# Loading the experts' down weights from GpSimd's queue in a mixture-of-experts layer

**Profile.** One profiled execution on the slowest core, in us unless ns is written; L12 is line 12 of the kernel. 1 busy time (PEld: TensorE's weight loads), 2 busy tenths in 40 slices (PEclk: granted clock), 3 DMA queues, 4 the chain that ended last, 5 costly groups with the idle time before them and its releaser, 6 DMA issues. The chain is left out here.

```text
span 1896.2 us, 22456 instructions
## 1 busy us (share of the span) xinstructions
PE 1622.8 (86%) x9429; PEld 1130.3 (60%) x9429; DVE 870.1 (46%) x1306; ACT 558.9 (29%) x955; POOL 192.5 (10%) x174
## 2 busy tenths in 40 slices
PE   4979888999999987877976887858799999999984
PEld 2756556887888755645754666647545555555541
DVE  5653644554355438685867666653611111111112
ACT  2312643443144323275453332222211111111110
POOL 0005001110011111200003122201000000000000
PEclk8988788999999999989988889879799999999997
DMA  9364002213431436201110000013279999999995
GB/s 374 146 255 159 1 26 64 89 38 107 135 108 32 119 107 122 89 1 46 46 45 0 2 2 2 2 45 136 93 278 415 419 418 418 418 406 411 415 407 206
DMA packets 120728, 312.98 MB, mean 165 GB/s; under 512 B 25776, under 2 KB 73904, under 8 KB 92848
## 3 DMA queue, kind: packets, MB, share of 16 engines
q1 hardware_dynamic: 102000, 235.33, 33.4%
q10 hardware_dynamic: 14016, 71.96, 9.3%
q0 software_dynamic: 4608, 4.21, 0.6%
HBM read 305.17 MB, written 18.87 MB: 171 GB/s over the span
## 5 line engine op out<-in xcount | busy, mean ns | idle before, releaser
L2322 PE MATMUL bank<-weight_ring,residual_T 128*64 128x512 f32 x768 | 230.3, 606 | 22.5 <-DMA weight_ring<-w_up_dram 8.5
L2322 PEld LDWEIGHTS bank<-weight_ring,residual_T 128*64 128x64 f32 x768 | 76.6, 139 | 148.7 <-issue 146.6
L2558 DVE TENSOR_TENSOR hidden<-hidden,bank 128x256 f32<-128x256 f32 x32 | 13.5, 422 | 300.2 <-ACT hidden L2620 300.2
L146 PE MATMUL bank<-mlp_hT_hi,w_mlp_hi 128*128 128x512 f32 x352 | 138.9, 394 | 9.0 <-DVE mlp_hT_lo L487 8.9
L350 DVE TENSOR_TENSOR w_mlp_lo<-weight_ring,w_mlp_hi 128x1024 fp32r<-128x1024 f32 (+1 forms) x60 | 79.8, 1332 | 129.1 <-ACT w_mlp_hi L343 129.1
L147 PE MATMUL bank<-mlp_hT_lo,w_mlp_hi 128*128 128x512 f32 x352 | 138.1, 392 | 0.0
L148 PE MATMUL bank<-mlp_hT_hi,w_mlp_lo 128*128 128x512 f32 x352 | 138.1, 392 | 0.0
L146 PE MATMUL bank<-hT_hi,w_hi 128*128 128x512 f32 (+2 forms) x272 | 117.3, 431 | 22.3 <-DVE w_lo L350 9.4
L350 DVE TENSOR_TENSOR w_lo<-weight_ring,w_hi 128x1024 fp32r<-128x1024 f32 x60 | 76.9, 1290 | 110.1 <-ACT w_hi L343 110.1
L2340 PE MATMUL bank<-expert_down,hidden 128*64 128x512 f32 x512 | 116.1, 593 | 0.5 <-ACT hidden L2624 0.5
L2322 PE MATMUL bank<-expert_up,residual_T 128*64 128x512 f32 x256 | 113.3, 596 | 0.0
(11 more groups left out here) (450 smaller groups left out, 3256.1 us busy)
## 6 DMA issues: line engine op xcount, KB each, us to landing
expert_down<-w_down_dram ACTq DMA_DIRECT2D x64, 1024.0 KB, 11.1
weight_ring<-w_gate_dram SPq DMA_DIRECT2D x48, 1024.0 KB, 8.4
weight_ring<-w_up_dram SPq DMA_DIRECT2D x48, 1024.0 KB, 18.1
weight_ring<-mod_w_dram SPq DMA_DIRECT2D x12, 2048.0 KB, 11.2
weight_ring<-w_in_dram SPq DMA_DIRECT2D x11, 2048.0 KB, 9.0
weight_ring<-ffn_up_dram SPq DMA_DIRECT2D x20, 1024.0 KB, 7.7
expert_up<-w_gate_dram SPq DMA_DIRECT2D x16, 1024.0 KB, 17.1
expert_up<-w_up_dram SPq DMA_DIRECT2D x16, 1024.0 KB, 21.9
```

The lines of the kernel that those rows point to most:

```text
L146: t.do.matmul(out, lhs[0], rhs[0], start=first, stop=False)
L2322: last = t.do.matmul(bank[half * CAP:(half + 1) * CAP, :], src[:, k, at:at + CAP], sides[half][:, k], start=k == 0, stop=k == DC - 1)
L2558: v.do.tensor_tensor(b, b, m.bank[p % 2][:, DE:2 * DE], ALU.mult).then_inc(sem["hid"], 1)
```

**Old kernel.**

- time, median of 3 runs: 1894.5 us (1893.57 to 1900.16)
- profiled execution: 1898.29 us, span 1896.2 us
- TensorE busy over the span: 1622.8 us (86%)
- ScalarE busy: 558.9 us (29%)
- GpSimd busy: 192.5 us (10%)
- HBM read: 305.17 MB
- queue of SyncE (q1, hardware): 235.33 MB
- queue of ScalarE (q10, hardware): 71.96 MB
- queue of GpSimd (q0, software): 4.21 MB
- a down load, issue to landing: 4.9 / 11.1 / 15.8 us (least, median, most)

**Task.**

```python
def expert_block(args):
    tok, e = args
    xb = h_pad[tok]
    hid = jax.nn.silu(xb @ w_gate[e]) * (xb @ w_up[e])
    return hid @ w_down[e]

out = lax.map(expert_block, (buf_tok.reshape(nb, MOE_BLOCK), block_expert))
out = (out.reshape(p_rows, d_).astype(jnp.float32) * buf_gate[:, None]).astype(h.dtype)
y = jnp.zeros((n + 1, d_), h.dtype).at[buf_tok].add(out)[:n]
```

**Change tried.** All `w_down` loads of the main pairs move from ScalarE's program to GpSimd's. GpSimd waits for the last weight piece of the layer before (`piece`), issues the first four loads, and then, after the scatter of each pair p, the loads of the two experts that take the slots of pair p (blocks 2p+4 and 2p+5). ScalarE issued the same two loads in the same step (there numbered by the pair p+1 whose `up` is in work), after it had copied that pair's turned hidden values. Loads, sizes and slots stay the same.

```diff
@@ def scalar(self, a):
         a.do.dma_start(self.wr, d["router_w"].rearrange("(k p) n -> p k n", p=P)).then_inc(S["router_in"], 16)
-        for e in range(4):
-            self.load_down(a, e)
         a.do.activation(self.ones_r, m.c("ones"), ACT.Copy).then_inc(S["constants_r"], 1)
@@ def pairs_scalar(self, a, sem, first, last):
             a.do.activation(self.hid[p % 2][:, DE:2 * DE], m.bank[2][:, 0:DE], ACT.Copy).then_inc(sem["hid_ready"], 1)
-            if p and not first:
-                for block in range(2 * p + 2, min(2 * p + 4, EXPERTS)):
-                    self.load_down(a, block)
             if quad + 1 < quads[1]:
@@ def gpsimd(self, g):
         rms_gather(g, self.m, 4, self.tmp)
+        g.wait_ge(self.m.sem["piece"], PIECES)
+        for e in range(4):
+            self.load_down(g, e)
         self.pairs_pool(g, self.main, 0, EXPERTS // 2)
@@ def pairs_pool(self, g, sem, first, last):
             g.do.indirect_dma_start(out=self.y_rows, out_offset=bass.IndirectOffsetOnAxis(ap=self.row_index[:, pr:pr + 1], axis=0),
                                     in_=self.y[p % 2], in_offset=None, bounds_check=PICKS - 1, oob_is_err=False).then_inc(sem[f"y{p % 2}_out"], 16)
+            if not first:
+                for block in range(2 * p + 4, min(2 * p + 6, EXPERTS)):
+                    self.load_down(g, block)
```

**Estimate beforehand.** The prediction took the kernel to be bound by the transfers where the change acts. With about 0 for the steady part and 2 to 4 us at the start, it summed to +2 us, 1896.5 us, range 1889 to 1911.

**Outcome.** New time over old: 1.0066, so slower.

| | before | after |
|---|---|---|
| time, median of 10 runs each | 1895.01 us (1891.09 to 1900.16) | 1908.65 us (1899.60 to 1916.34) |
| ratio, 95% interval | | 1.0066 (1.0047 to 1.0084) |
| profiled execution | 1898.29 us, span 1896.2 | 1914.25 us, span 1912.4 |
| TensorE's wait for the router's weights | 6.1 us | 16.1 us |
| a down load, issue to landing, median | 11.1 us | 13.2 us |

The kernel became slower by 0.66%; the ratio makes that 12.5 us.

A forecast was written before the change was run, and what follows sets the result against it.

The forecast's parts named there:

- The failed step: At the start, before the experts: the router's weights land 2 to 4 us later, all of it on the path.
- The steady part: In the expert pairs: down loads issued about 2 us later, bytes and slots unchanged, effect on time about 0.
- slack: In the expert pairs: a down load that is 2 us later still keeps some 8 us before its use.
- the transfers bind wherever the change acts: In both expert stretches: the 16 DMA engines are busy throughout, at 418 and 414 GB/s, with no idle time to win.
- The rival: Expert traffic: GpSimd's software queue takes 10% longer for its third, adding 15 us, to 1910 us; no separate chance given.
- The chances: For the whole kernel: faster by over 0.5% 0.09, within 0.5% 0.66, slower 0.25.

**Why the prediction was right in its direction and range, and short in its sum.**

**The main cause.** The four first down loads, 4 MB in rows of 8 KB, went out 2.3 us before the router's weights and from another queue. The DMA engines gave the two queues one packet each in turn (165 and 164 in 3 us), and the router's weights are 1,024 packets of 288 bytes. TensorE's wait for them rose from 6.1 to 16.1 us, and the experts could not begin sooner, since the choice of the experts follows from that product. The proof is in three kernels. With these four loads alone moved to GpSimd's queue, the kernel took 1904.8 us against 1895.5, with a wait of 16.0. With the four on SyncE's hardware queue it took 1902.49, with a wait of 15.9. The whole change with one added wait, so that the four follow the router's weights, took 1896.71, with a wait of 6.2 and a ratio of 1.0002 (0.9983 to 1.0021).

The Trainium skill states the rule (DMA: Bandwidth & Descriptors, Queues, rings and completion order): each DMA engine goes round the queue rows that have work, a packet at a time. The counts of 165 to 164, of 162 to 161, and of 72, 71 and 78 with three queues agree with it. The page says that a packet typically has 9 to 17 descriptors. Whether a row is one descriptor no run here shows, but the turn measured was one row, of 8 KB or of 288 bytes: in 0.32 us the 16 engines moved 16 of each.

**The failed step is the size of one term.** The prediction said that the start is what can move, gave the right reason (GpSimd doesn't wait for the root of the norm, so its 4 MB would be under way about 2 us ahead, from another queue), and put 2 to 4 us on the landing of the router's weights. It measured 10.0. The prediction gives no working for the 2 to 4 us, and the sum took the lowest of them. The count that mattered was that of packets: 64 for each DMA engine, each of which may stand behind one of 0.31 us. At 0.32 us for the two that would be about 20 us. The down loads ran dry after some 11 us, and half of the 1,024 packets then passed within one (512 of them from 1339 to 1340 us). When the same bytes were stored in 128 rows, the wait fell to 8.7 us with all other loads as they were.

**The steady part was put at 0; the traces have about 2 us, the timings don't resolve it.** The prediction had the loads 2 us later in each step. They were: the first reload came 26.6 us behind the first expert product before, 28.7 after. It said that the later issue would be covered by slack and that the full DMA engines leave nothing to win or lose. The slack held: the longest landing of a down load rose from 15.8 to 17.9 us, and in neither profile did TensorE wait for one. That the transfers bind wherever the change acts did not hold. In the kernel before, the chain that ended last runs through TensorE for the first 191 us of the expert stage and goes through gate and up loads only from there; in the change these loads enter it after 145 us. In the profiles the expert stage takes 492.0 to 492.6 us with the reloads on ScalarE's queue and 494.8 to 497.0 with them on GpSimd's. Timed, the two kernels that keep the reloads on GpSimd without the delay at the start are at 1.0007 (0.9985 to 1.0029) and 1.0002 (0.9983 to 1.0021), so such a difference is neither confirmed nor excluded. Whether it comes from the later issue or from the queue was not tried.

The two terms, 10.0 and 2.2 us (492.6 to 494.8), make 12.2, beside 12.5 measured. The agreement is closer than the terms deserve. From the router's product to the first expert product the two profiles differ by another 1.8 us (47.3 and 49.1), which has no explanation here, and the 10 us of wait were timed at 8.7 us (4.7 to 12.7, by the interval of the ratio) when the four first loads alone were moved.

**The rival did not happen at its size.** The strongest way to another side was a software queue that moves its bytes 10% worse, for 15 us. Over 180 us of the expert stage, from 60 us behind its first product, the rate was 419 GB/s before and 416 in the change. It was 418 both with the first four loads back on ScalarE and with them behind the router's weights, with the DMA engines full in all. A cost of a few tenths of a per cent isn't excluded.

**The chances.** The range of 1889 to 1911 us held the 1908.65 by luck: its upper part had been left for the software queue, and another mechanism filled it. Within 0.5% had been given 0.66 and slower by more 0.25; the time is 0.66% above, with the lower end of its interval at 0.47%.

**What to carry to other kernels.**

Where a load moves to another queue, ask first what it will now overtake: inside one queue the order of the program protects a small transfer that the critical path waits for, and between queues nothing does. Cost such a small transfer by its packets, not its bytes: per DMA engine, the number of its rows times the duration of a large packet of every other queue with work, until those queues run dry. Either hold the large loads until it has landed, which cost nothing measurable here as they were needed 70 us later, or store it in long rows, which recovered 7.4 of the 10 us of wait and about half of the lost time (1901.8 us).

**What the runs showed of the hardware.**

Two queues with work took turns one row each, of 8 KB or of 288 bytes: 165 packets to 164 between software and hardware queue, 162 to 161 between two hardware queues, and 72, 71 and 78 between three, where the rows of the third were of 2,304 bytes. In company a row of 8 KB held an engine 0.31 us and one of 288 bytes 0.02. Alone but for the ends of other loads, 1,024 rows of 288 bytes passed within about 3 us; in company they had moved fewer than half of their number in 12 us (10, 115, 164 and 162 in four stretches of 3 us).

GpSimd's software queue carried 71.32 MB, and the rate of all queues was within 1% of that without it (416 to 418 GB/s beside 418 to 419). An issue held GpSimd for 546 ns at the median and 775 at most. The Trainium skill warns that VectorE can keep GpSimd from writing its descriptors (SBUF — State Buffer, SBUF: two separate sides, the box on the "DVE blocks DMA" trap). These 64 issues show no such stall, but they are no test of it: the page names a float32 copy from SBUF to SBUF, and VectorE's copies in the expert stage read banks (`y<-bank`, `residual_T<-bank`).
